# Values of tiles 5 to 7 spread over eight slots of a gather pipeline, and the ring of rows held at four until slot 12

### What does this kernel compute?

```python
def hybrid_mixer(h, ...):
    z = h @ w_in                       # q, k, v, convolution columns
    q, k = rmsnorm(q), rmsnorm(k)      # per head
    a = diff_attention(q, k, v, lam)   # causal, 4 heads of two softmaxes each
    ...
    return jnp.concatenate([a, u, c], axis=-1) @ w_out

def peer(h, wq, keys, u_tab, v_tab):   # in chunks of tokens
        q = (xc @ wq).reshape(PEER_CHUNK, PEER_HEADS, 2, PEER_QDIM // 2)
        sub = jnp.einsum("thcd,hcnd->thcn", q, keys)
        s_top, i_top = lax.top_k(sub, PEER_TOPK)
        cand = s_top[:, :, 0, :, None] + s_top[:, :, 1, None, :]
        sel_s, sel_i = lax.top_k(cand, PEER_TOPK)
        ...                            # eid = expert numbers, 16 per head
        g = jax.nn.softmax(sel_s, axis=-1)
        ue = u_tab[eid]
        act = jax.nn.gelu(jnp.einsum("thkd,td->thk", ue, xc), approximate=False)
        ve = v_tab[eid]
        return jnp.einsum("thk,thkd->td", (g * act), ve)

x = x + hybrid_mixer(rmsnorm(x, norm1_g), ...)
x = x + peer(rmsnorm(x, norm2_g), ...)
```

### Which lines change?

Three things in the schedule change. The 27 steps of the values of tiles 5 to 7 went into slots 0 to 4 and now go into slots 0 to 7, five of them in slot 0, with the key steps of tiles 6 and 7 each moved by up to one slot. The constant `OPEN` goes from 8 to 12, so that the first twelve gathers use the four key places alone. And the steps of the queries and choices are packed closer: pair 1 of piece 0 in slots 7 to 11 (from 3 to 8), pairs 2 and 3 in eight slots each (from fourteen); the attention of piece 1 has slots 10 to 39 to itself, and the first query of piece 1 follows in slots 47 to 54. The amount of work stays the same.

```diff
--- before.py
+++ after.py
@@ -64,7 +64,7 @@
 
 KEY_ROWS, VALUE_ROWS = (0, 1, 2, 3), (4, 5, 6, 7)
 ROWS = len(KEY_ROWS + VALUE_ROWS)
-OPEN = 8
+OPEN = 12
 
 AHEAD_OF = 8
 
@@ -222,19 +222,22 @@
         for i, step in enumerate(steps):
             at[first + i * (last - first) // len(steps)].append(step)
 
-    first, *rest = [values_of(n) + [("value_out", n)] for n in LATE]
-    at[0] += first + [("key_norm", LATE[1]), ("key_sums", LATE[2])]
-    at[1] += [("key_norm", LATE[2]), ("turn_k", LATE[1])]
-    at[2] += [("turn_k", LATE[2])]
-    spread([x for steps in rest for x in steps], 1, 5)
-    spread(query_steps(0, 1), 3, 9)
+    late = [x for n in LATE for x in values_of(n) + [("value_out", n)]]
+    at[0] += late[:5] + [("key_norm", LATE[1])]
+    at[1] += [("key_sums", LATE[2]), ("turn_k", LATE[1])]
+    at[2] += [("key_norm", LATE[2])]
+    at[3] += [("turn_k", LATE[2])]
+    spread(late[5:], 1, 8)
+    spread(query_steps(0, 1), 7, 12)
     for s in range(PIECES):
         for p in range(1, PAIRS):
             if (s, p) == (0, 1):
                 continue
             due = s * SLOTS + p * TOPK - AHEAD_OF - 1
-            spread(query_steps(s, p), due - TOPK + 2, due)
-    spread(attention_steps(1) + query_steps(1, 0), 8, SLOTS - AHEAD_OF - 1)
+            spread(query_steps(s, p), due - (8 if s == 0 else TOPK - 2), due)
+
+    spread(attention_steps(1), 10, 40)
+    spread(query_steps(1, 0), SLOTS - AHEAD_OF - 9, SLOTS - AHEAD_OF - 1)
     return at
```

### Where does the old version spend its time?

One profiled execution on the slowest core, in us unless ns is written; L12 is line 12 of the kernel. 1 busy time (PEld: TensorE's weight loads), 2 busy tenths in 40 slices (PEclk: granted clock), 3 DMA queues, 4 the chain that ended last, 5 costly groups with the idle time before them and its releaser, 6 DMA issues.

```text
span 587.4 us, 5578 instructions; the slowest of 8 cores (582.6 to 587.4 us)
## 1 busy us (share of the span) xinstructions
PE 425.7 (72%) x1726; PEld 195.7 (33%) x1726; DVE 314.6 (54%) x778; ACT 226.1 (38%) x573; POOL 171.7 (29%) x168
## 2 busy tenths in 40 slices
PE   2899998899996585849757847756666866466664
PEld 1787876647762232424213202211210310001100
DVE  3567863334542764943674484476457448443442
ACT  4642366322332383763253325325234323422222
POOL 4011121111445123323535243333432433323300
PEclk9999999999999798888888566766955665755556
DMA  8979653523879999899999999999999999999993
GB/s 235 341 214 345 234 199 123 189 82 110 254 255 319 341 336 341 297 310 341 336 340 343 342 320 339 345 338 340 335 327 338 343 344 336 340 336 331 341 346 136
DMA packets 26301, 172.75 MB, mean 294 GB/s; under 512 B 4000, under 2 KB 4128, under 8 KB 8224
## 3 DMA queue, kind: packets, MB, share of 16 engines
q0 software_dynamic: 18432, 134.23, 67.7%
q1 hardware_dynamic: 7840, 38.17, 19.4%
HBM read 171.86 MB, written 0.52 MB: 293 GB/s over the span
## 4 chain that ended last, share of the span: by engine, by line
DMA 46%; PE 26%; DVE 14%; ACT 8%; issue 5%; SPq 1%; POOL 0%; DVEq 0%; POOLq 0%; ACTq 0%
DMA rows<-in_table,expert 40%; PE out_ps L883 6%; DVE rows L1382 5%; PE out_ps L758 5%; DMA own<-in_own_t 3%; DMA wq_late<-in_wq 3%; PE turn_ps L726 2%; PE wide_ps L758 2%; PE wide_ps L778 2%; PE turn_ps L850 2%; DVE conv L1160 1%; ACT act_out L1071 1%; PE wide_ps L818 1%; PE wide_ps L734 1%; PE turn_ps L795 1%
## 5 line engine op out<-in xcount | busy, mean ns | idle before, releaser
L883 PE MATMUL out_ps<-rows,diag 128*64 128x512 f32 x512 | 199.3, 873 | 134.1 <-ACT diag L1074 126.6
L1382 DVE CUSTOM_DVE_ANT_0 rows<-rows,h 128x1024 f32<-128x1024 f32 x128 | 155.9, 1224 | 143.9 <-DMA rows<-in_table,expert 143.1
L672 POOL DMA_INDIRECT rows<-in_table,expert x128 | 140.6, 1099 | 264.5 <-PE out_ps L883 248.7
L883 PEld LDWEIGHTS out_ps<-rows,diag 128*64 128x64 f32 x512 | 33.7, 173 | 261.7 <-ACT diag L1074 243.2
L1069 ACT ACTIVATE act_out<-act_in 128x1 f32<-128x1 f32 x128 | 25.9, 202 | 235.9 <-DVE act_in L1382 233.1
L1074 ACT ACTIVATE diag<-ident_dup,act_out 128x64 f32<-128x64 f32 x128 | 44.5, 348 | 4.2
L1071 ACT ACTIVATE act_out<-act_out,gate 128x1 f32<-128x1 f32 x128 | 37.7, 294 | 4.3
L677 POOL TENSOR_TENSOR group_r<-group_r,minus_half 128x8 f32<-128x8 f32 x11 | 21.1, 1917 | 52.8 <-DVE group_r L1200 52.7
L758 PE MATMUL out_ps<-w_hi,x_hi 128*128 128x512 f32 x56 | 23.7, 423 | 13.9 <-DVE w_kv_lo L1265 12.4
L758 PE MATMUL out_ps<-w_kv_lo,x_hi 128*128 128x512 f32 x56 | 22.5, 402 | 0.0
L758 PE MATMUL out_ps<-w_hi,x_t_lo 128*128 128x512 f32 x56 | 22.5, 401 | 0.0
(11 more groups left out here) (196 smaller groups left out, 563.5 us busy)
## 6 DMA issues: line engine op xcount, KB each, us to landing
wq_pair<-in_wq SPq DMA_DIRECT2D x3, 2048.0 KB, 10.3
w_conv<-in_w_conv SPq DMA_DIRECT2D x5, 1024.0 KB, 16.9
w_kv<-in_w_kv SPq DMA_DIRECT2D x8, 512.0 KB, 14.4
x_tok<-in_x_tok SPq DMA_DIRECT2D x8, 512.0 KB, 16.6
w_out<-in_w_out SPq DMA_DIRECT2D x1, 4096.0 KB, 15.5
wq_late<-in_wq SPq DMA_DIRECT2D x2, 2048.0 KB, 16.2
x_t<-in_x_t SPq DMA_DIRECT2D x4, 512.0 KB, 13.1
w_q<-in_w_q SPq DMA_DIRECT2D x1, 2048.0 KB, 19.8
```

What stands on the lines that cost most here:

```text
L672: pool.indirect_dma_start(rows[b][:], None, table, bass.IndirectOffsetOnAxis(ap=expert[:, g:g + 1], axis=0)).then_inc(gathered[b], 16)
L883: last = pe.matmul(sum_place(g // SLOTS, half), diag[g % DIAGS][:], rows[ROW_PLACE[g]][:, D + half * HALF:D + (half + 1) * HALF], start=Fa ...
L1382: dve.tensor_tensor_reduce(out=row[:, 0:D], in0=row[:, 0:D], in1=h2[g // SLOTS][:], scale=1.0, scalar=0.0, op0=ALU.mult, op1=ALU.add, accu ...
```

### What were the times without the change?

| what | value |
|---|---|
| median of 3 runs | 591.31 us (590.9 to 609.18) |
| profiled execution, its own time | 589.55 us |
| its span, slowest core | 587.4 us |
| TensorE busy | 425.7 us (72%) |
| VectorE busy | 314.6 us (54%) |
| ScalarE busy | 226.1 us (38%) |
| GpSimd busy | 171.7 us (29%) |
| moved by DMA | 172.75 MB, of it 134.23 MB by the gathers |
| chain that ended last | DMA 46%, PE 26%, DVE 14%, ACT 8%, issue 5% |

### Faster or slower?

New time over old: 0.9966, so close to no change.

| | before | after |
|---|---|---|
| median | 591.74 us | 589.64 us |
| ratio, 95% interval | | 0.9966 (0.9956 to 0.9976) |
| profiled execution, its span | 587.4 us | 586.8 us |
| GpSimd busy | 171.7 us | 167.9 us |
| HBM read | 171.86 MB | 171.86 MB |

The kernel is 0.34% faster by the ratio, 2.0 us; the two medians lie 2.1 us apart.

The account below looks back on a forecast made before the run. From about 155 us on the prediction took the kernel to be bound by the transfers of expert rows. Its one counted gain, 2.5 us of idle DMA time, gave 591.3 - 2.5 = 588.8 us, range 584 to 596.

Parts of the forecast that it names:

- The kernel is bound by row transfers, and the change can act only through idle DMA time.: From about 155 us on: no byte or instruction removed, so gain only where DMA idles, loss only by new gaps.
- 2.5 of 3.05 us at 165 us come back.: Stretch 165:170, DMA share 0.39, 3.05 us idle: some 2.5 us of it expected back.
- The hole closes because the first sum comes 2.0 us sooner, and because GpSimd is free.: Slot 0: five value steps for eight bring the sum 2.0 us sooner; moved key step frees GpSimd for fifth gather.
- The idle time at 240 to 250 us stays.: Gaps of 1.95 us where attention and a choice of experts meet; nothing was counted there.
- Rows 12 to 15 are in flight, about 12 us of transfer, which covers the wait for pair 1's experts.: Experts come in slot 11, row 16 could be gathered after slot 8; about 12 us in flight should cover it.
- three terms: Some 2.5 us back at 165:170, nothing counted at 240:250, and the wait for pair 1's experts covered by transfers.
- The rival: TensorE waits for rows, clock halves, 22 steps in slots 1 to 7 cost 15 us: 606 us; slower by over 2%, 0.07.

### Why was the prediction right, and where a step of it failed?

The main cause of the gain of 0.34% (591.74 to 589.64 us, ratio 0.9966, 0.9956 to 0.9976) is that the DMA engines stand idle for less time where the gathers of expert rows begin: 1.5 us for 3.4 us in 160 to 175 us (the hole at 165 us). The part of the change that suffices for it is the key step of tile 7, moved by one slot. That step alone, with nothing else changed, took 588.57 us against 591.2 us, ratio 0.9954 (0.9942 to 0.9967). GpSimd works its list in order, and the norm of that tile stood ahead of the fifth gather: the sum that freed the row's place ended at 161.69 us, the gather issued at 165.75 us. The step is enough, but for the idle time it is not needed: with it alone put back into the changed kernel the idle DMA time from 155 to 570 us was 6.3 us, as low as with it moved.

- *The kernel is bound by row transfers, and the change can act only through idle DMA time.* Right. The bytes are the same, 171.86 MB; idle DMA time from 155 to 570 us fell from 7.9 to 6.3 us (mean of eight cores), the time by 2.0 us.
- *2.5 of 3.05 us at 165 us come back.* Right in kind, somewhat large in size. The hole in 160 to 175 us went from 3.4 to 1.5 us, 1.9 us less. The prediction freed GpSimd for the fifth gather and did not ask what the moved norm holds then: it holds the sixth, which issued 2.9 us after the sum that it needed (163.93 to 166.83 us), and DMA stood idle in 168.5 to 169.5 us.
- *The hole closes because the first sum comes 2.0 us sooner, and because GpSimd is free.* The first sum did start 1.9 us sooner (160.68 to 158.81 us), but the second reason weighs more than the prediction gave it. With the key step alone moved the fifth gather issued 3.8 us sooner relative to the first (14.3 us after it for 18.1), with TensorE's work as before, and the hole fell to 1.2 us. With only the key step put back into the whole change the fifth gather issued 1.8 us sooner (16.3 us), the hole was 1.8 us and the ratio 0.9982 (0.9961 to 1.0003). On the fifth gather the two add up (12.5 us with both); on the hole they do not.
- *The idle time at 240 to 250 us stays.* Wrong: it went from 0.8 us to none. The spread values, the ring of four and the later key steps without the packed queries closed it, and so did the packed queries alone; the key steps alone did not (1.2 us). Why is not settled.
- *Rows 12 to 15 are in flight, about 12 us of transfer, which covers the wait for pair 1's experts.* Wrong. This is the step that failed. GpSimd waited 11.3 to 13.2 us on the eight cores and DMA stood idle for 1.5 us in 200 to 215 us, where it had 0.1 us. With pair 1's query and choice put back to slots 3 to 8 that hole closed to 0.1 us. The transfers in flight were not too few: on the slowest core the place of row 16 came free at about 195.8 us, with the sum of row 8, and DMA had work until about 211 us, 15 us. The wait was longer than the prediction allowed, and it named no length for it. VectorE took the choice in between other work. Some of its instructions in the changed kernel (start, duration; those between are left out):

```profile
197.18 0.49 DVE L1320 MAX8 best<-sub 128x8 f32<-128x128 f32 x2 [1.88 <-ACT sub L1056]
...
199.01 1.22 DVE L1385 CUSTOM_DVE_ANT_0 rows<-rows,h 128x1024 f32<-128x1024 f32 x1
...
204.63 1.22 DVE L1249 TENSOR_REDUCE neg_max<-wide_ps 128x1 f32<-128x1024 f32 x1
205.77 1.22 DVE L1385 CUSTOM_DVE_ANT_0 rows<-rows,h 128x1024 f32<-128x1024 f32 x1
...
209.46 0.17 DVE L1309 SCALAR_TENSOR_TENSOR expert<-chosen 128x16 uint32<-128x16 f32 x1
```

GpSimd's gathers, the last that had its expert numbers and the next:

```profile
197.68 0.95 POOL L675 DMA_INDIRECT rows<-in_table,expert  x1 [0.30 <-issue]
210.14 0.94 POOL L675 DMA_INDIRECT rows<-in_table,expert  x1 [11.51 <-DVE expert L1309]
```

and stretches of 1 us of the same core:

```profile
210.00:211.00 1.00, 1.00 (x2) 0.48 (x3) 0.00 (x0) 1.00 (x1) 0.86 (x1) 0.50 0.92 385
211.00:212.00 1.00, 1.00 (x3) 0.48 (x2) 0.38 (x3) 0.99 (x4) 0.69 (x2) 0.50 0.24 98
212.00:213.00 1.00, 1.00 (x2) 0.20 (x2) 1.00 (x2) 0.98 (x3) 0.70 (x2) 0.74 0.04 8
213.00:214.00 1.00, 0.39 (x2) 0.00 (x0) 0.73 (x3) 0.99 (x2) 0.96 (x1) 1.00 1.02 295
```

From 197.18 us until the numbers stood at 209.63 us VectorE had no pause: between the steps of the choice it did the dot products of rows 10 and 11, neither of which waited for its row, and a row maximum of the attention. DMA was still at a share of 0.92 when the gather issued at 210.14 us, and ran out of work about 1 us later; the new transfers flowed only from 213 us, 2.9 us after the issue began. So two terms were missing, the other work in VectorE's list and the time from an issue to its transfers.

The 588.8 us came close to the 589.64 us in part by luck: of three terms one was 0.6 us too large and one missed 0.8 us won, and the third missed 1.4 us lost. The rival, TensorE's clock at half in the slots of the values and 15 us lost, did not come: in 155 to 185 us the granted clock stayed at 1.00, its upper level of 2.4 GHz, with TensorE busy for at least 4.47 us of every 5.

The whole change is not shown to be better than the moved key step alone: 0.9966 (0.9956 to 0.9976) against 0.9954 (0.9942 to 0.9967), intervals that overlap, and idle DMA of 6.3 and 6.2 us. With the spreading and packing the hole at 240 us closes and one at 210 us opens, and the late query and choice of pair 1 make the latter. Which of `OPEN` at 8 or 12 is better inside the change was not tried.

### What carries over to other kernels?

When an engine with an in-order list both issues the transfers of a full ring and does small work in between, look for transfers that issue later than the event that frees their buffer: here one small step ahead of one gather held its issue by 4 us, and moving it alone made the kernel 0.46% faster. Look then at what the moved step holds instead, here the sixth gather for 2.9 us. Sum the idle DMA time by stretches over all cores before and after, since transfers that run earlier also reach the next late decision sooner, and the idle time can come back there. For a decision that gates transfers, count the engine that makes it with all its other work, and the time from the issue until transfers flow.

### What did the runs show of the hardware?

The norm on GpSimd is a power of only 8 numbers a partition, and took 1.63 us at the shortest and 2.54 to 2.58 us in the slots shown here; the issue of a gather of 1 MB takes it 0.94 us in the median and up to 1.95 us in the changed kernel. With DMA out of work, the engines moved data again only 2.3 us after the issue began in the kernel before (165.75 to 168.0 us), and 2.7 us (166.83 to 169.5 us) and 2.9 us (210.14 to 213.0 us) in the changed kernel. That is on the slowest core, read to half a microsecond; on cores 0, 1, 2 and 5 of the kernel before the same gather took 1.5 to 2.2 us to set them going. A gather's time from issue to landing was 7.3 us at the shortest, 19.4 us in the median and 26.3 us at the most in the changed kernel, though 1 MB at 340 GB/s is 3.1 us; by this estimate most of it is time in the queue.

Part of that queue is other traffic. In the changed kernel a load of 2 MB of query weights was issued at 172.91 us, and the gather of 174.64 us landed 16.05 us later, with at most four gathers in flight:

```profile
172.91 0.33 SPq L527 DMA_DIRECT2D wq_pair<-in_wq  x1
```

```profile
174.64 16.05 DMA rows<-in_table,expert
```

The Trainium skill, "DMA: Bandwidth & Descriptors", Queues, rings and completion order, says that each DMA engine takes turns between the queues that have work for it; this landing fits that: the last four gathers up to it and the load are 6.3 MB, and from 169.5 us, when the engines moved data again, to the landing at 190.7 us they moved 6.6 MB. The gathers alone would be 12.3 us at 340 GB/s, against 21.2 us. This is an estimate, as no run here took the load away.
